# Prompt attention with the queries on partitions, a column of ones beside the values, and row norms

### What does this kernel compute?

```python
def ctx_self_attn(q, k, v, sink):              # prompts, block of queries
    s = jnp.einsum('bqkgd,blkd->bkgql', qblk, k) * D ** -0.5
    # heads b: softmax over concatenate([sink, s])[..., 1:]; heads a: softmax(s)
    return jnp.einsum('bkgql,blkd->bqkgd', p, v)

def merge_heads(oa, ob, g_a, g_b, w_out):
    return jnp.concatenate([rmsnorm(oa, g_a), rmsnorm(ob, g_b)], axis=-1) @ w_out

h = modulate(rmsnorm(xp, g_mix_pre), sh1, sc1)
qa, ka, va, qb, kb, vb = project(h, w_in)
oa = ctx_self_attn(qa, ka, va, None)           # 8 heads of 64
ob = ctx_self_attn(qb, kb, vb, sink_b)         # 8 heads of 64, 2 key heads
xp = xp + gt1 * rmsnorm(merge_heads(oa, ob, g_grp_a, g_grp_b, w_out), g_mix_post)
h = modulate(rmsnorm(xp, g_ffn_pre), sh2, sc2)
xp = xp + gt2 * rmsnorm(conv_ffn(h, w_up, conv_w, conv_b, w_down), g_ffn_post)
```

### What does the change do?

The probabilities become the stationary operand of `pv`, so the outputs have queries on partitions; each head's 64 value columns get a 65th of ones, whose output is the sum. VectorE takes reciprocals of four sums per query and multiplies. The group norm becomes a row norm (`ng`: Square with accumulation, Ln, Exp on ScalarE, one scaled multiply on VectorE), and the result is transposed on TensorE (`on`) and evicted by ScalarE into the layout that `wo` reads. The sample's attention keeps its form. The list changes too: four modulation steps, pairs of up-weight loads, the post-norm steps of the last output tiles (a step of its own, `yg`) and the first `up` steps stand elsewhere.

```diff
 # schedule, attention of the prompts
-                    late.append((len(out) + 1, ("gn", n // 4)))
+                    late += [(len(out) + 1, ("ng", n // 4)), (len(out) + 2, ("on", n // 4))] if n < NUP else [(len(out) + 1, ("gn", n // 4))]
 # schedule, positions (units of the sample's attention)
-    more = {7: [("cm", 8)], 12: [("cm", 9)], 24: [("gt", 10)], ends[6]: [("gt", 11)], ends[6] + 1: [("gr", 1)]}
+    more = {9: [("cm", 8)], 19: [("cm", 9)], 29: [("gt", 10)], ends[6] + 2: [("gt", 11)], ends[6] + 3: [("gr", 1)]}
 # schedule, between the sample's attention and the FFN
-    s += [("m2P", 1), ("wo", 3, 0)] + oa[-1] + [("wo", 3, 1), ("woA", 4, 0), ("woA", 4, 1), ("rs", 3), ("res", 3), ("nq", 13)]
-    s += [("wo", 4, 0), ("wo", 4, 1), ("nr", 13), ("nx", 13), ("wo", 5, 0), ("rs", 4), ("res", 4), ("nq", 14), ("wo", 5, 1), ("t2", 3)]
-    s += [("nr", 14), ("nx", 14), ("rs", 5), ("hy",), ("up", 0), ("res", 5), ("nq", 15), ("hs", 0), ("hx",), ("nr", 15), ("nx", 15)]
-    s += [("up", 1), ("t2", 4), ("hs", 1), ("hh",), ("up", 2), ("t2", 5)]
+    s += [("wo", 3, 0), ("yg", 3, 0), ("m2P", 1)] + oa[-1] + [("wo", 3, 1), ("yg", 3, 1), ("woA", 4, 0), ("woA", 4, 1), ("rs", 3), ("res", 3), ("nq", 13)]
+    s += [("wo", 4, 0), ("yg", 4, 0), ("wo", 4, 1), ("yg", 4, 1), ("nr", 13), ("nx", 13), ("wo", 5, 0), ("yg", 5, 0), ("rs", 4), ("res", 4)]
+    s += [("wo", 5, 1), ("t2", 3), ("nq", 14), ("yg", 5, 1), ("nr", 14), ("nx", 14), ("rs", 5), ("res", 5), ("hy",), ("nq", 15), ("up", 0), ("up", 1)]
+    s += [("nr", 15), ("nx", 15), ("t2", 4), ("up", 2), ("hs", 0), ("hx",), ("t2", 5), ("hs", 1), ("hh",)]
 # TensorE, pv of a prompt unit
-                for what in range(2):
-                    for k2 in range(2):
-                        for p in range(2):
-                            lo = 64 * p
-                            c0 = (2 * i + p) * 64 if i < 4 else 512 + p * 64
-                            ins = pe.e.matmul(pb[lo:lo + 64, what * 256:(what + 1) * 256], lhsT=ones64[:] if what else V_P[:, 2 * s + k2, c0:c0 + 64],
-                                              rhs=PT[u % 4][:, p, k2 * 256:(k2 + 1) * 256], start=(k2 == 0), stop=(k2 == 1), tile_position=(0, lo))
+                for a2 in range(2):
+                    for p in range(2):
+                        o = 65 * (2 * a2 + p)
+                        for k2 in range(2):
+                            ins = pe.e.matmul(pb[:, o:o + 65], lhsT=PT[u % 4][:, p, k2 * 256 + a2 * 128:k2 * 256 + a2 * 128 + 128],
+                                              rhs=V_P[:, 2 * s + k2, 2 * i + p if i < 4 else 8 + p, :], start=(k2 == 0), stop=(k2 == 1))
 # TensorE, new step
+            elif k == "on":
+                for a2 in range(2):
+                    for c in range(4):
+                        ins = pe.e.transpose(out=psb[BANKS[st][0]][:, (4 * a2 + c) * 128:(4 * a2 + c) * 128 + 128], in_=ORn[:, a2, c * 128:(c + 1) * 128], identity=identb[:])
 # ScalarE: Ln and Exp of the sums (fin) only for the sample's pairs; new step
+            elif k == "ng":
+                act.wait_ge(dve_attn, ("ot", 4 * g + 3))
+                for a2 in range(2):
+                    ins = act.e.activation(out=gjunk[a2][:], in_=OR[g % 2][:, a2, :], func=AF.Square, accum_out=gss[:, o + a2:o + a2 + 1])
+                act.e.activation(out=grs[:, o:o + 2], in_=gss[:, o:o + 2], func=AF.Ln, scale=1.0 / 512, bias=epsb[:, 0:1])
+                act.e.activation(out=grs[:, o:o + 2], in_=grs[:, o:o + 2], func=AF.Exp, scale=-0.5)
 # VectorE, fin of a prompt unit (sink heads add esR to the sums first), and ng
-                dve.e.tensor_tensor(out=OT[n // 4 % 2][:, n % 4, 0:w], in0=src, in1=Rb[n % 2][:, 0:w], op=ALU.mult)
+                dve.e.reciprocal(out=rec[:], in_=sums)
+                dve.e.tensor_tensor(out=OR[n // 4 % 2][...], in0=pv[:, :, :, 0:64], in1=rec[:].unsqueeze(3).to_broadcast([128, 2, 2, 64]), op=ALU.mult)
+                for a2 in range(2):
+                    ins = dve.e.scalar_tensor_tensor(out=ORn[:, a2, :], in0=OR[g % 2][:, a2, :], scalar=grs[...],
+                                                     in1=ggR[:, g % 2 * 512:g % 2 * 512 + 512], op0=ALU.mult, op1=ALU.mult)
 # GpSimd: squares only for the sample's pairs; V_P gets [128, 4, 10, 65]; loads of up weights
-                if n in (NUP + 2, NUP + 3, NUP + 5, NUP + 6, NUP + 7):
+                if n in (NUP + 2, NUP + 4, NUP + 5, NUP + 6, NUP + 7):
 # banks
         elif k == "up":
-            b = (2 * UP_PP[st[1]], 2 * UP_PP[st[1]] + 1)
+            b = (2 * UP_PP[st[1]],)
+        elif k in ("hy", "hs"):
+            b = (2 * UP_PP[2] + 1,)
```

More of the change, by code:

```diff
@@ L26 @@
     ("ckt", [128, 5, 256]), ("cv", [128, 2, 640]),
-    ("cst", [128, 384]), ("w_mod", [12, 4, 128, 1024]),
+    ("cst", [128, 392]), ("ggrow", [1, D]), ("w_mod", [12, 4, 128, 1024]),
     ("w_a", [3, 4, 128, 1024]), ("w_qb", [4, 128, 1024]), ("w_kv", [2, 128, 1024]),
@@ L145, in attn @@
                 if n % 4 == 3:
-                    late.append((len(out) + 1, ("gn", n // 4)))
+                    late += [(len(out) + 1, ("ng", n // 4)), (len(out) + 2, ("on", n // 4))] if n < NUP else [(len(out) + 1, ("gn", n // 4))]
         st += [x for k, x in late if k == len(out)]
         out.append(st)
-    out.append([x for k, x in late if k == len(out)])
+    while any(k >= len(out) for k, _ in late):
+        out.append([x for k, x in late if k == len(out)])
     return out
@@ L216, in bank_table @@
         k = st[0]
-        if k in ("nq", "nr", "nx", "mod", "m2P", "rs", "res", "fin", "wc", "hx", "hh"):
+        if k in ("nq", "nr", "nx", "mod", "m2P", "rs", "res", "fin", "wc", "hx", "hh", "yg", "ng"):
             continue
@@ L274, in evict_table @@
             n += 1
+        elif k == "on":
+            ev[st] = "act"
         elif k == "t2":
@@ L307, in emit @@
     l_wm = [sem("l_wm%d" % i) for i in range(4)]
+    l_gg = sem("l_gg")
     l_wst = [sem("l_wst%d" % i) for i in range(2)]
@@ L317, in emit @@
     keep = Arena(nc, 16512, 55936)
-    cst = keep.take("cst_s", [128, 384], F32)
+    cst = keep.take("cst_s", [128, 392], F32)
     identb = keep.take("identb", [128, 128], BF16)
@@ L337, in emit @@
     hjunk = keep.take("hjunk", [128, 2, 8], F32)
+    esR = keep.take("esR", [128, 4, 2], F32)
+    rsum = keep.take("rsum", [128, 2, 2], F32)
+    rrec = [keep.take("rrec%d" % i, [128, 2, 2], F32) for i in range(2)]
+    gss = keep.take("gss", [128, 4], F32)
+    grs = keep.take("grs", [128, 4], F32)
     hss = keep.take("hss", [128, 4], F32)
@@ L376, in emit @@
     OT = [a.take("OT%d" % i, [128, 4, NO], F32) for i in range(2)]
+    OR = [Arena(nc, k_lo + i * 16 * NO, a.pos).take("OR%d" % i, [128, 2, 512], F32) for i in range(2)]
     v_lo = a.pos
@@ L381, in emit @@
     rt_hi = a.pos
+    gg_lo = a.pos
     sq = a.take("sq", [128, 4, NO], BF16, 64)
@@ L384, in emit @@
     rg = a.take("rg", [128, NO], F32)
+    ggR = Arena(nc, gg_lo, a.pos).take("ggR", [128, D], F32)
     wm = [a.take("wm%d" % i, [128, 8, 512], BF16) for i in range(2)]
@@ L391, in emit @@
     junk = a.take("junk", [128, D], BF16)
+    or_ = Arena(nc, y_lo, xn_lo - 2048)
+    ORn = or_.take("ORn", [128, 2, 512], BF16)
+    gjunk = [or_.take("gjunk%d" % i, [128, 512], BF16) for i in range(2)]
     ja_ = Arena(nc, xn_lo - 2048, xn_lo)
@@ L406, in emit @@
     tail = R2 + 90880
-    p_ = Arena(nc, tail, tail + 18432)
+    p_ = Arena(nc, tail, tail + 18560)
     QT_P = p_.take("QT_P", [128, 8, 512], BF16)
     KT_P = p_.take("KT_P", [128, 5, 512], BF16)
-    V_P = p_.take("V_P", [128, 4, 640], BF16)
+    V_P = p_.take("V_P", [128, 4, 10, 65], BF16)
     wm_ = Arena(nc, tail, tail + 18432)
     wm += [wm_.take("wm%d" % i, [128, 8, 512], BF16) for i in range(2, 4)]
-    kb_ = Arena(nc, tail + 18432, END)
+    kb_ = Arena(nc, tail + 18560, END)
     kbf = [kb_.take("kbf%d" % i, [128, 640], BF16) for i in range(4)]
@@ L439, in emit @@
     gpcol = cst[:, 334:366].rearrange("p (w r n) -> p w r n", w=2, r=2)
+    sinkR = cst[:, 382:390].rearrange("p (i h) -> p i h", h=2)
     xhT = cst[:, 366:382].rearrange("p (r k) -> p r k", r=2)
@@ L641, in outputs @@
                         pe.wait_ge(pool_cast, ("V", t))
-                for what in range(2):
-                    for k2 in range(2):
-                        for p in range(2):
-                            lo = 64 * p
-                            c0 = (2 * i + p) * 64 if i < 4 else 512 + p * 64
-                            ins = pe.e.matmul(pb[lo:lo + 64, what * 256:(what + 1) * 256], lhsT=ones64[:] if what else V_P[:, 2 * s + k2, c0:c0 + 64],
-                                              rhs=PT[u % 4][:, p, k2 * 256:(k2 + 1) * 256], start=(k2 == 0), stop=(k2 == 1), tile_position=(0, lo))
+                    pe.wait_ge(dve_norm, "v1")
+                for a2 in range(2):
[4 more added lines that the diff above has]
+                                              rhs=V_P[:, 2 * s + k2, 2 * i + p if i < 4 else 8 + p, :], start=(k2 == 0), stop=(k2 == 1))
```

(125 more changed lines are left out.)

### What does the profiler show before the change?

One profiled execution on the slowest core, in us unless ns is written; L12 is line 12 of the kernel. 1 busy time (PEld: TensorE's weight loads), 2 busy tenths in 40 slices (PEclk: granted clock), 3 DMA queues, 4 the chain that ended last, 5 costly groups with the idle time before them and its releaser, 6 DMA issues.

```text
span 426.5 us, 7509 instructions; the slowest of 8 cores (419.9 to 426.5 us)
## 1 busy us (share of the span) xinstructions
PE 348.8 (82%) x2700; PEld 192.1 (45%) x2700; DVE 222.9 (52%) x404; ACT 181.9 (43%) x327; POOL 112.3 (26%) x141
## 2 busy tenths in 40 slices
PE   0321898957698899499799669999999999999995
PEld 0221543334355545144454345555555555444442
DVE  0311221687543532267649638977777777333322
ACT  2620022573245326337565547555555555132111
POOL 8020222230227421022220102755443333300000
PEclk9999999986789999869999799999999999999998
DMA  7999999998476999999979493799997000011121
GB/s 190 262 175 156 171 188 239 295 163 146 48 138 91 112 207 171 166 135 158 171 135 162 77 212 53 114 148 167 172 166 132 2 2 0 2 49 50 51 76 72
DMA packets 22116, 55.67 MB, mean 131 GB/s; under 512 B 1824, under 2 KB 3264, under 8 KB 21824
## 3 DMA queue, kind: packets, MB, share of 16 engines
q0 software_dynamic: 16000, 42.07, 62.0%
q1 hardware_dynamic: 5520, 11.03, 8.4%
q10 hardware_dynamic: 560, 2.10, 1.6%
HBM read 88.32 MB, written 5.78 MB: 221 GB/s over the span
## 4 chain that ended last, share of the span: by engine, by line
PE 61%; DMA 20%; DVE 6%; ACT 6%; issue 5%; POOL 1%; another core or an unknown queue 0%; DVEq 0%; ACTq 0%; POOLq 0%
PE pp L684 26%; PE pp L773 13%; PE pp L521 12%; DMA wka<-w_a 11%; DMA wm<-w_mod 6%; DMA HB<-nabias 3%; PE pp L720 3%; ACT PT L912 1%; ACT h2T L960 1%; PE pp L513 1%; PE pp L595 1%; DVE OTnP L1168 1%; PE pp L676 1%; PE pp L577 1%; DVE junk L999 1%
## 5 line engine op out<-in xcount | busy, mean ns | idle before, releaser
L684 PE MATMUL pp<-h2T,wu 128*128 128x260 bf16 (+1 forms) x704 | 118.1, 330 | 7.3 <-ACT smN L859 3.5
L684 PEld LDWEIGHTS pp<-h2T,wu 128*128 128x128 bf16 x704 | 68.7, 98 | 55.1 <-issue 10.3
L912 ACT ACTIVATE PT<-pp 128x516 bf16<-128x516 f32 (+5 forms) x52 | 41.6, 812 | 52.4 <-PE pp L595 27.3
L968 ACT ACTIVATE ta<-pp,cst_s 128x772 f32<-128x772 f32 x44 | 43.3, 991 | 45.5 <-PE pp L684 45.5
L1354 POOL TENSOR_TENSOR aT<-ta,ta 128x772 bf16<-128x772 f32 x22 | 40.1, 1823 | 78.8 <-DVE ta L1238 58.1
L773 PE MATMUL pp<-wd,aT 128*128 128x512 bf16 x264 | 57.1, 379 | 0.2 <-POOL aT L1354 0.2
L1235 DVE SCALAR_TENSOR_TENSOR ta<-pp,cst_s,ta 128x771 f32<-128x771 f32 x44 | 44.8, 1019 | 20.2 <-ACT ta L968 20.1
L1238 DVE SCALAR_TENSOR_TENSOR ta<-pp,cst_s,ta 128x771 f32<-128x771 f32 x44 | 44.9, 1021 | 4.6
L773 PEld LDWEIGHTS pp<-wd,aT 128*128 128x128 bf16 x264 | 25.8, 98 | 31.4 <-issue 0.5
L1332 POOL TENSOR_TENSOR sq<-OT 128x256 bf16<-128x256 f32 (+1 forms) x23 | 18.0, 784 | 76.5 <-DVE OT L1148 76.4
L513 PE MATMUL pp<-identb,xn 128*128 128x128 bf16 x128 | 12.2, 252 | 25.8 <-DVE xn L1007 25.3
(11 more groups left out here) (192 smaller groups left out, 468.2 us busy)
## 6 DMA issues: line engine op xcount, KB each, us to landing
wm<-w_mod POOLq DMA_DIRECT2D x11, 1024.0 KB, 24.6
wu<-w_up POOLq DMA_DIRECT2D x22, 512.0 KB, 12.5
wd<-w_down POOLq DMA_DIRECT2D x11, 512.0 KB, 16.9
HB<-nabias POOLq DMA_DIRECT2D x4, 580.5 KB, 16.2
xws<-xw POOLq DMA_DIRECT2D x4, 512.0 KB, 72.5
wo<-w_out POOLq DMA_DIRECT2D x1, 2048.0 KB, 23.2
Gbc<-gscr SPq DMA_DIRECT2D x2, 1024.0 KB, 12.9
y_p<-xP SPq DMA_DIRECT2D x8, 256.0 KB, 2.0
```

Of the source, the lines that this page charges most:

```text
L684: ins = pe.e.matmul(pu[:, lo:hi], lhsT=wu[g % NWU][:, kc, gv, :], rhs=h2T[:, kc, lo:hi], start=(kc == 0), stop=(kc == 7))
L912: act.e.activation(out=PT[u % 4][:, :, 0:width], in_=src, func=AF.Exp).then_inc(act_attn.h, act_attn.tick(("exp", u)))
L968: act.e.activation(out=ta[g % 2][gv][:], in_=pp[UP_PP[u % 4]][:, 0:NH2], func=AF.Identity, bias=cbT[:, ch:ch + 1], scale=cwT[:, ch, 1:2]). ...
```

### What were the times without the change?

| | us |
|---|---|
| time, median of 3 runs | 428.9 (427.1 to 430.25) |
| the profiled execution: time / span of its slowest core | 428.02 / 426.5 |
| TensorE (PE) busy | 348.8 (82%) |
| VectorE (DVE) busy | 222.9 (52%) |
| ScalarE (ACT) busy | 181.9 (43%) |
| GpSimd (POOL) busy | 112.3 (26%) |

### What did the forecast say?

No engine was seen as full in the prompts' attention; a chain of waits between ScalarE and VectorE, in list order, set the time. Gains 4 + 6 + 1 + 2 = 13 us, less about 2 for full DMA queues: 418 us, range 409 to 428.

### Did it help?

Run time went up by 1.6%.

The changed kernel is slower: 435.9 us (median, 434.7 to 436.8) against 429.4 us for the kernel before on the same chip, ratio 1.0161 with a 95% interval of 1.0124 to 1.0198. Its slowest core has a span of 435.7 us (core 4).

A forecast was written before the change was run, and what follows sets the result against it.

The forecast's parts named there:

- the 4 to 5 us of the prompts' attention: Prompts' attention, 84 to 142 us: of 14.5 us that TensorE idles, 4 to 5 come back; the sum takes 4.
- the 6.5 and 1 us of the moved modulation steps: Modulation steps: the 6.5 us weight wait vanishes, the 1.9 us bias wait may shrink; the sum takes 6 and 1.
- The size of ScalarE's relief: Prompts' attention: some 14 us of Ln and Exp leave ScalarE, 2.5 against 0.9 us a group added; roughly 6 us net.
- The new order before the FFN gives back about 2 us.: Between 226 and 254 us: of 7.4 us that TensorE idles, the new list order gives back about 2.
- The way to the other side that was named: Last modulation load's wait returns, new transposes lock ScalarE and VectorE in step: nothing gained, about 432 us; no separate chance.

### Why was the prediction wrong?

The forecast was 418 us: 13 us of gain, less 2. The kernel became 6.5 us slower. The main cause of the loss is a term that the sum put at nothing without a reason: the new form reads the group-norm weights along the free axis, so it loads them as a 512 KB broadcast over the partitions, issued at 58 us, while the DMA engines are full (share 1.05 from 58 to 73 us in the kernel before, 1.03 in the changed one). With this load alone taken out (the tile filled with ones, so the gain left out) the changed kernel took 430.1 instead of 435.9 us.

That explains why the kernel is slower, and not why the 11 us of forecast gain are missing: without the load it is still no faster than the kernel before (ratio 1.0028). For that two terms of the sum failed as well, the 4 to 5 us of the prompts' attention and the 6.5 and 1 us of the moved modulation steps.

- **The load.** On core 2 the query weights landed 69.1 us after their issue instead of 66.8, the sample rows some 2 us later as well. TensorE waited 4.2 us for the weights instead of 1.2 (1.9 to 5.6 over the cores, at most 1.2 before), and the first `pv` began at 82.5 instead of 78.7 us. The Trainium skill ("Trainium Kernel Development and Optimization", Key Constraints) says that DMAs issued from different engines run on the same 16 DMA engines and interleave; the trace agrees: the broadcast came from SyncE's queue, and GpSimd's queue, which carries the query weights and the sample rows, moved 1.60 MB between 58 and 73 us where it had moved 2.22. Issued at 81 us instead, the load took 25.0 us to land and held up the first row norm for 15.6 us (444.9 us in all): there was no free slot a little later either.

- **"4 to 5 us of TensorE's idle time back in the prompts' attention."** This step failed too. From first to last `pv` the time fell from 70.2 to 66.3 us on core 2, but from there to the sample's first scores it rose from 10.6 to 16.8. Part of that is only work in another place: the list of the prompts' attention has one more step, so more projections stand behind the last `pv`. Together it is 83.1 instead of 80.8 us. The old group norm let TensorE sum the squares and go on; now its transposes stand one unit (a pair of heads) behind the squares, so that VectorE waits for ScalarE, and TensorE for VectorE. In the timeline of TensorE (changed kernel) the gate rows (two small matmuls that turn the gates of the residual into rows) wait behind VectorE's row norm, and the last transposes behind theirs:

```profile
139.89 0.58 PE L757 MATMUL pp<-ident,Gcol 128*16 128x128 f32 x2 [3.58 <-DVE QT_O L1030]
...
158.23 0.61 PE L728 MATMUL pp<-identb,ORn 128*128 128x128 bf16 x8 [2.58 <-DVE V_W L1033]
```

  With the multiply and the transposes two units later the kernel took 433.0 us; with that and without the load 428.6, against 430.1 with the load alone taken out. In this last pair TensorE is idle from 84 to 175 us on core 2 for about the same time (17.1 us with the multiply later, 16.7 without), but the longest wait for the row norm or at the gate rows is 2.3 instead of 3.6 us, and the clock is higher. The stretch from 84 to 142 us, first without the load, then with the multiply later too:

```profile
84.00:142.00 58.00, 44.86 (x428) 28.20 (x425) 36.04 (x99) 25.69 (x46) 7.94 (x11) 0.78 0.66 114
```

```profile
84.00:142.00 58.00, 44.83 (x518) 29.14 (x517) 40.05 (x111) 26.06 (x47) 12.10 (x17) 0.87 0.77 140
```

  TensorE is busy equally long and gets through 518 instead of 428 recorded matmuls, if of another mix; on all eight cores the clock there is 0.85 to 0.89 instead of 0.76 to 0.79. So by these rows the later multiply gives back clock and not idle time. That the length of single waits decides it is not shown. In the changed kernel the clock was 0.50 for some 6 us behind the wait of 3.58 us, and for some 3 us behind the one of 2.58 us; in the kernel without the load the same wait of 2.58 us at the last transposes was followed by full clock.

  With both costs out of the way the step comes near to its forecast, and the gain is lost further on. Averaged over the cores, from the first `pv` to the sample's first scores it takes 77.3 us instead of 80.8 before, and the sample's attention behind it 66.3 instead of 61.4. The moved modulation steps alone, in the kernel before, account for 2.2 of these 4.9 us (63.6 us); the rest no run separates.

- **The size of ScalarE's relief.** I took 2.5 us for a group's squares, small activations and eviction; it measures 3.1 (two squares of 0.62 with two accumulator reads of 0.19, then 0.30, 0.20 and 1.02 us). By the prediction's own figures the net relief is 7.6 us (14 less four times 1.6) and not roughly 6; by the traces of core 2 it is about 4.5 (13.5 us of Ln and Exp of the sums and 3.5 of the old group norm go, 12.5 come). Relief of an engine that is half idle did not decide anything.

- **"6.5 us of waiting for modulation weights vanish, the bias wait may shrink."** The first half came true, the second was wrong. These steps, moved alone in the kernel before, gave 430.3 us, ratio 1.0040: no gain. The prediction saw that two up-weight loads now queue behind the bias, and missed that a modulation load, issued when the moved step is done, now goes out directly ahead of it. GpSimd's issues in the kernel before and then in the changed one (start, duration):

```profile
183.32 0.81 POOL L1253 DMA_DIRECT2D wm<-w_mod  x1 [10.25 <-PE pp L577]
...
198.09 0.53 POOL L1259 DMA_DIRECT2D HB<-nabias  x1 [2.44 <-PE pp L630]
```

```profile
195.83 0.81 POOL L1321 DMA_DIRECT2D wm<-w_mod  x1 [3.87 <-PE pp L649]
196.64 0.54 POOL L1327 DMA_DIRECT2D HB<-nabias  x1
```

  Before, 14.8 us lay between the two; now 0.8. The wait for the bias grew from 1.9 to 4.7 us (3.7 in one stand, 1.0 in a second), and towards the end of the first the clock fell. Stretches of 2 us of the changed kernel:

```profile
206.00:208.00 2.00, 1.87 (x10) 0.67 (x8) 1.50 (x7) 1.14 (x3) 0.08 (x1) 1.00 1.17 197
208.00:210.00 2.00, 0.00 (x0) 0.00 (x0) 1.79 (x4) 0.00 (x0) 1.61 (x3) 1.00 0.98 144
210.00:212.00 2.00, 0.41 (x2) 0.14 (x2) 0.27 (x1) 0.00 (x0) 0.00 (x0) 0.67 1.04 173
212.00:214.00 2.00, 2.00 (x16) 0.70 (x14) 0.00 (x0) 0.89 (x1) 0.00 (x0) 0.50 1.07 152
...
228.00:230.00 2.00, 2.00 (x18) 1.41 (x18) 0.45 (x2) 0.00 (x0) 0.00 (x0) 0.50 0.94 150
230.00:232.00 2.00, 2.00 (x14) 0.85 (x11) 0.69 (x2) 0.81 (x2) 0.00 (x0) 0.71 1.05 160
```

  TensorE stands for 3.7 us, and then works at half speed (1.2 GHz) from about 211 to 231 us. In the kernel before, the 6.5 us wait also brought half clock, but only from 178 to 188 us, of which TensorE had work for 6:

```profile
176.00:178.00 2.00, 0.00 (x0) 0.00 (x0) 0.00 (x0) 0.11 (x1) 0.00 (x0) 0.95 1.09 177
178.00:180.00 2.00, 0.00 (x0) 0.00 (x0) 0.00 (x0) 0.00 (x0) 0.00 (x0) 0.50 1.06 190
...
188.00:190.00 2.00, 2.00 (x25) 0.83 (x25) 1.73 (x6) 1.37 (x4) 0.93 (x2) 0.99 1.09 186
```

  That adds up, as an estimate from these rows: 6.5 us of waiting gone, 2.8 come back at the bias, and half of 18 us of work at 0.50 (about 9) against half of 6 (about 3) makes 6 more, so 2 us lost; measured from the sample's first scores to its last `pv` 64.7 against 63.4 us, 1.3 lost. The Trainium skill ("TensorE: Matmul & The Clock Gate", HAM oscillation) tells of this, waits for DMA between bursts of matmuls that send the clock to half, so that the work behind them starts slowly; the trace agrees with 3.7 us of waiting ahead of the fall.

- **"The new order before the FFN gives back about 2 us."** This agrees with the traces: 1.6 us on core 2 from the sample's last `pv` to the down projection (0.1 to 3.5 over the cores, 1.5 on average). No run changed the order alone.

- **The way to the other side that was named**, a returning wait at the modulation weights and ScalarE and VectorE in lockstep, 432 us: the waits between ScalarE and VectorE at the row norm were there, the wait came back at the bias and not at the weights, and the load was missed.

What stays open: why the half clock lasts 10 us in one case and 20 in the other (in the first TensorE had, among its 6 us of work, eight `wo` matmuls of 512 columns that took 3.6 us, in the second almost only the small matmuls of the attention), and whether the modulation steps could stand so that neither the weights nor the bias are waited for; no run tried it.

### What carries over to other kernels?

A new layout brings its own constants: look for the load that fills them, and read from the trace what share the DMA engines have at that moment; half a megabyte in a full stretch cost more here (5.7 us) than the new attention returned at its best (3.5 us on average over the cores). A step that is moved moves the loads that it releases, so a wait taken away at one transfer is to be looked for at the next one in the queue. Where engines work in order, put the consumer of a chain across engines far enough behind it: here that gave TensorE a higher clock (0.87 instead of 0.78 in one stretch) with as much idle time as before.

### What did the runs show of the hardware?

Eight matmuls of 65 columns with 128x128 stationary probabilities did the work of a prompt unit's `pv`, sums included, in 0.35 to 0.37 us on the chain of waits at full clock, where eight of 256 columns in pairs of half the array took 0.56: turning the product was not a cost for TensorE. The transposes that the turned result needs come on top (3.3 us for the four groups on core 2, part of it at half clock). A 512 KB broadcast load took 14.5 us to land when issued at 58 us and 25.0 when issued at 81 us, in both cases with the engines full (share 1.03 from 58 to 73 us, 1.05 from 81 to 106). A half clock that began towards the end of a wait of 3.7 us lasted for some 20 us, with TensorE at work for about 18 of them.
